# Gated one-hot rows of a dense expert tile: moved from ScalarE to GpSimd in a two-layer PEER network

**Profiler page.** How to read it: one execution, slowest core, us unless ns; L and a number is a source line. 1 busy time by engine, 2 the same in 40 slices (tenths; PEclk the granted TensorE clock), 3 DMA queues, 4 the chain that set the end, 5 groups by cost and what they waited for, 6 DMA issues and landing times.

```text
span 3583.1 us, 27058 instructions
## 1 busy us (share of the span) xinstructions
PE 2630.2 (73%) x7540; PEld 1332.6 (37%) x7540; DVE 2464.1 (69%) x5309; ACT 957.2 (27%) x2169; POOL 1867.2 (52%) x1659
## 2 busy tenths in 40 slices
PE   8999997565565465499999885666554465599996
PEld 3546773222222223444443432222222224344442
DVE  3563437787888878966655438788778878866655
ACT  2003331011136575700000211111156657400000
POOL 0001214777777775544443016777777784544442
PEclk9999999788777787599999998898877786699998
DMA  8671025999999997799999147999999997899997
GB/s 298 235 257 71 1 75 177 330 324 324 339 334 340 337 351 271 236 378 386 380 389 382 67 139 250 325 337 343 328 320 335 335 336 241 287 378 373 376 393 279
DMA packets 295942, 1044.13 MB, mean 291 GB/s; under 512 B 30336, under 2 KB 30720, under 8 KB 295424
## 3 DMA queue, kind: packets, MB, share of 16 engines
q0 software_dynamic: 231744, 847.35, 65.6%
q1 hardware_dynamic: 64064, 195.21, 14.4%
HBM read 1040.34 MB, written 2.10 MB: 291 GB/s over the span
## 4 chain that ended last, share of the span: by engine, by line
DMA 29%; PE 22%; POOL 21%; DVE 17%; issue 9%; ACT 1%; SPq 0%; DVEq 0%; ACTq 0%; POOLq 0%
POOL r L581 15%; DMA r<-peer_v,idx 11%; DMA modb<-peer_v,idx 11%; POOL modb L581 6%; DMA r<-peer_u,idx 5%; PE ps L937 3%; DVE r L1434 3%; DVE ps L1551 3%; PE ps L789 3%; DMA modb<-peer_u,idx 2%; PE ps L721 2%; PE ps L731 2%; PE ps L811 2%; PE ps L872 2%; PE ps L739 2%
## 5 line engine op out<-in xcount | busy, mean ns | idle before, releaser
L581 POOL DMA_INDIRECT r<-peer_u,idx x768 | 883.4, 1150 | 689.2 <-DVE r L1434 316.0
L1434 DVE CUSTOM_DVE_ANT_0 r<-r 128x1024 f32<-128x1024 f32 x768 | 925.6, 1223 | 356.7 <-DMA r<-peer_u,idx 351.9
L937 PE MATMUL ps<-r 128*128 128x512 f32 x680 | 421.1, 753 | 366.7 <-DMA r<-peer_v,idx 316.2
L581 POOL DMA_INDIRECT r<-peer_v,idx x340 | 395.8, 1164 | 285.5 <-DVE ps L1551 213.8
L1008 PE MATMUL ps<-r 128*128 128x512 f32 x1152 | 507.8, 596 | 13.0 <-DMA r<-peer_v 13.0
L1008 PE MATMUL ps<-modb,r 128*128 128x512 f32 x896 | 398.6, 597 | 17.4 <-DMA modb<-peer_v 17.3
L581 POOL DMA_INDIRECT modb<-peer_u,idx x256 | 315.7, 1233 | 128.4 <-issue 76.2
L1434 DVE CUSTOM_DVE_ANT_0 modb<-modb,r 128x1024 f32<-128x1024 f32 x256 | 308.2, 1223 | 85.1 <-DMA modb<-peer_u,idx 82.5
L937 PEld LDWEIGHTS ps<-r 128*128 128x128 f32 x680 | 138.4, 225 | 589.0 <-issue 465.3
L937 PE MATMUL ps<-modb,r 128*128 128x512 f32 x344 | 200.3, 712 | 210.5 <-ACT r L1157 112.9
L1008 PEld LDWEIGHTS ps<-r 128*128 128x128 f32 x1152 | 219.5, 191 | 292.8 <-issue 274.1
(11 more groups left out here) (194 smaller groups left out, 3456.6 us busy)
## 6 DMA issues: line engine op xcount, KB each, us to landing
r<-peer_v SPq DMA_DIRECT2D x144, 512.0 KB, 6.8
modb<-peer_v SPq DMA_DIRECT2D x112, 512.0 KB, 6.8
r<-w_mod POOLq DMA_DIRECT2D x20, 2048.0 KB, 8.5
r<-w_query SPq DMA_DIRECT2D x8, 2048.0 KB, 12.4
r<-w_qkv SPq DMA_DIRECT2D x6, 2048.0 KB, 11.4
r<-peer_u,idx POOLq DMA_INDIRECT x768, 6.1
r<-w_mod SPq DMA_DIRECT2D x4, 2048.0 KB, 16.0
r<-bias_in SPq DMA_DIRECT2D x3, 2048.0 KB, 11.1
```

The lines of the kernel that those rows point to most:

```text
L581: pool.indirect_dma_start(out=dst, out_offset=None, in_=table, in_offset=bass.IndirectOffsetOnAxis(ap=idx[:, t, col:col + 1], axis=0)).the ...
L937: ins = pe.matmul(ps[:, half, :], diag[:, z % 4, :], v_row[z % VS][:, half * BIG:(half + 1) * BIG], start=(z == 0), stop=(z == HK - 1), sk ...
L1434: dve.tensor_tensor_reduce(u_row[c], u_row[c], hx[t], 1.0, 0.0, ALU.mult, ALU.add, out).then_inc(u_free, 1)
```

**Starting point.**

- time, median of 3 runs: 3574.1 us (3565.07 to 3582.12)
- profiled execution: 3584.9 us, span 3583.1 us
- busy over the span: PE 73%, VectorE 69%, GpSimd 52%, ScalarE 27%
- 1160 to 1260 us (first layer, tile 0's one-hot rows): PE 51.03, VectorE 82.00, ScalarE 59.70, GpSimd 76.45 us busy, DMA share 0.93, 336 GB/s
- 2700 to 2800 us (the same in the second layer): PE 50.03, VectorE 81.09, ScalarE 60.81, GpSimd 78.09 us busy, DMA share 0.93, 335 GB/s
- ScalarE's Abs on one-hot rows: 512, first at 1044.5 us, last at 2943.9 us

**Reference program.**

```python
        s_a, i_a = lax.top_k(s[:, :, 0], PEER_TOPK)
        s_b, i_b = lax.top_k(s[:, :, 1], PEER_TOPK)
        ...
        idx = jnp.take_along_axis(cand_i, pos, axis=-1)
        g = jax.nn.softmax(top_s, axis=-1).astype(xt.dtype)
        act = jax.nn.gelu(jnp.einsum('thkd,td->thk', u_tab[idx], xt), approximate=False)
        return jnp.einsum('thk,thkd->td', g * act, v_tab[idx])
```

**Change tried.** GpSimd makes the gated one-hot rows of a, `(iota == a) * gate`, in one tensor_scalar for each token, between its gathers. ScalarE makes only the plain rows of b, `relu(1 - |b - iota|)`. PE waits for both.

```diff
+                def gates_0(g):
+
+                    if g == 0:
+                        pool.wait_ge(tr_ok, 3 * L + 1)
+                    if g >= 2:
+                        pool.wait_ge(w0_ps, NGRP * L + g - 1)
+                    for q in range(4):
+                        ins = pool.tensor_scalar(ab0[g % 2][:, 0, q, :], iota128[:], tr[0][:, 0, 4 * g + q:4 * g + q + 1],
+                                                 tr[0][:, 2, 4 * g + q:4 * g + q + 1], ALU.is_equal, ALU.mult)
+                    ins.then_inc(a0_ok, 1)
+
...
+                        if (n, k) in W0_AT:
+                            gates_0(W0_AT[n, k])
...
                     pe.wait_ge(ab0_ok, NGRP * L + g + 1)
+                    pe.wait_ge(a0_ok, NGRP * L + g + 1)
...
-                    for s in range(2):
-                        for q in range(4):
-                            ins = act.activation(ab[:, s, q, :], iota128[:], ACT.Abs, scale=-1.0,
-                                                 bias=tr[0][:, s, 4 * g + q:4 * g + q + 1])
+                    for q in range(4):
+                        ins = act.activation(ab[:, 1, q, :], iota128[:], ACT.Abs, scale=-1.0,
+                                             bias=tr[0][:, 1, 4 * g + q:4 * g + q + 1])
                     oh.step(ins)
-                    oh.step(act.activation(ab, ab, ACT.Relu, scale=-1.0, bias=ones[:, 0:1]))
-                    for q in range(4):
-                        ins = act.activation(ab[:, 0, q, :], ab[:, 0, q, :], ACT.Copy,
-                                             scale=tr[0][:, 2, 4 * g + q:4 * g + q + 1])
-                    ins.then_inc(ab0_ok, 1)
+                    act.activation(ab[:, 1], ab[:, 1], ACT.Relu, scale=-1.0, bias=ones[:, 0:1]).then_inc(ab0_ok, 1)
```

More of the change, by code:

```diff
@@ L343, in build @@
         ab0_ok = sem("ab0_ok")
+        a0_ok = sem("a0_ok")
         a1_ok = sem("a1_ok")
```

**Predicted.** The prediction took GpSimd to bound the kernel where the change acts. New instructions 164 us, less 35 slack, less 20 shorter gathers, plus 40 for contention and the second operation: about +150 us, 3720 us, range 3650 to 3820 us.

**Effect.** Run time went up by 7.2%.

The changed kernel takes 3832.2 us (median, 3820.82 to 3838.02) against 3576.4 us before: a ratio of 1.0716 (95% interval 1.0677 to 1.0754), so some 256 us more. The profiled execution took 3838.02 us, span 3836.2 us.

What follows compares the result with a forecast made beforehand.

Steps and rivals of the forecast that it cites:

- GpSimd bounds the stretch, and ScalarE doesn't: From 1080 us, 200 us: GpSimd busy 154.1 us, waiting only 2.1 us for PE; ScalarE's saved work sits mostly off the chain.
- The rival, that the DMA engines pace the gathers: In the gather stretches, new GpSimd work fits into held-up time; about 3570 us. Chances: faster by over 0.5% 3%, within 0.5% 4%.
- The length of a new instruction: GpSimd's one-hot rows: 0.642 us each, 164 us in all; contention and second operation add 0.15 us each, 40 us.
- a gather of 0.94 us against one of 1.99 us: GpSimd's row gathers: 0.94 us where VectorE is idle, up to 1.99 us while it runs dot products back to back.
- The gathers get shorter by 20 us: GpSimd's row gathers: with VectorE idle more often they shorten, by an estimated 20 us in all.
- Slack gives back 35 us: GpSimd's idle time in both stretches: about 11 us per 200 absorbs new work, some 35 us in all.
- the 11 us in 200 that were read as slack: GpSimd's idle time from 1080 us beyond fixed gaps: 9.0 us waiting for a freed u row, 2.1 us for PE.
- ScalarE loses 3.4 us of work a group: ScalarE's one-hot rows, per group of four tokens: four Abs, half the Relu and four Copies go, about 3.4 us.

**Why the direction was right and the size wrong.**

The forecast was +150 us, 3720 us with a range to 3820 us; the kernel took 3832.2 us, 256 us more than before. The main cause is GpSimd's own time: it already paced the row gathers where the change acts, and the 256 new instructions take 305 us there, 1.196 us each. Of that 1.196 us, 0.79 us is the instruction, and about 0.40 us is time in which VectorE's dot products (one for each gathered u row) hold it up. A stretch below is the part of a layer from the gather ahead of the first group of new instructions to the one behind the last; there is one in each of the two layers.

- *GpSimd bounds the stretch, and ScalarE doesn't: right.* With the GpSimd instructions added and ScalarE's work left as it was, the kernel took 3838.7 us, as slow as the change. With ScalarE's work cut alone it took 3579 us (ratio 0.9988, 0.9972 to 1.0005). In the changed kernel the chain of waits from 1080 to 1280 us consists of GpSimd's gathers, its new instructions and its gaps alone. With one new instruction in each step, not four in a row, it took 3847 us, so it is the total and not the bunching.
- *The rival, that the DMA engines pace the gathers: not so.* From 1080 to 1280 us they stood at a share of 0.93 and moved 336 GB/s before the change. With the dot products replaced by sums, the kernel before moved 384 GB/s there, at a share of 1.00. In the changed kernel the share was 0.72.
- *The length of a new instruction: the step that failed.* The forecast took 0.642 us from a one-operation tensor_scalar in attention and added one estimate of 0.15 us for the second operation and the contention with VectorE together: 0.79 us. The second operation alone is 0.19 us (least time 0.780 us with it, 0.591 us without), so the whole estimate is used up by it, and 0.79 us is the instruction without contention. The contention is 1.196 - 0.79 = 0.40 us each, over 256 instructions 104 us, about as much as the miss of 106 us. With the dot product replaced by a one-input sum of the same length, the instruction fell to 0.795 us and the cost of the change from 256 to 149.5 us.
- *The warning stood in the profile.* The prediction itself set a gather of 0.94 us against one of 1.99 us beside dot products, and VectorE was 82% busy from 1160 to 1260 us. The row that the price came from was of attention, where no such dot products run. Of the 256 new instructions, 163 overlap a dot product and take 1.41 us on average; the other 93 take 0.82 us. With sums the same split gives 0.794 us for the 180 that overlap a sum and 0.799 us for the others.
- *The gathers get shorter by 20 us: as measured* (521.3 us before and 501.4 us after in both stretches).
- *Slack gives back 35 us: too much.* Gaps and waits shrank by 23 us. Beyond the usual gap of 0.3 us, the waits for a buffer were 15 us in both stretches, and they went to zero; the other 8 us are mainly shorter gaps around a group of new instructions (0.17 us behind the group at 1180.95 us). Of the 11 us in 200 that were read as slack, the wait for PE was seven usual gaps, and only 7.4 us were more than such gaps.
- *ScalarE loses 3.4 us of work a group: too much, without effect on the sum.* With ScalarE's half alone its busy time on these rows fell by about 2.8 us a group.

Of the miss of 106 us, these account for 104 us: 102 us too little for the new instructions (306 us measured, 204 us forecast with the 0.15 us) and 12 us too much for slack, less 10 us that the rest of the program gave back.

Whether an instruction of GpSimd is held up depends on which engine started first. Two gathers of the kernel before (start, length, engine):

```profile
1192.44 0.94 POOL L581 DMA_INDIRECT modb<-peer_v,idx  x1 [0.30 <-issue]
1192.56 1.22 DVE L1434 CUSTOM_DVE_ANT_0 r<-r 128x1024 f32<-128x1024 f32 x1 [1.23 <-DMA r<-peer_u,idx]
...
1197.21 1.23 DVE L1434 CUSTOM_DVE_ANT_0 r<-r 128x1024 f32<-128x1024 f32 x1
1197.41 1.83 POOL L581 DMA_INDIRECT r<-peer_u,idx  x1 [0.30 <-issue]
```

Over that trace, 734 gathers start while a dot product runs. They take 1.40 us on average: 0.95 us when under 0.2 us of the dot product is left, and 1.95 us when 1.0 to 1.2 us is left. The 277 gathers that were under way when a dot product started take 0.96 us. The gather of 0.94 us at 1189.90 us that the prediction called one with VectorE idle is of this second kind, as a dot product starts at 1190.10 us; the length is right all the same, since the 111 gathers with VectorE really idle take 0.94 us. The new instructions behave alike: 104 start in a dot product and take 1.71 us, and 59 are under way when one starts and take 0.88 us.

A timeline of the changed kernel shows groups of four new instructions:

```profile
1180.95 3.35 POOL L615 TENSOR_SCALAR r<-iota,r 128x128 f32<-128x128 f32 x4
1180.95 0.42 DVE L1482 FIND_INDEX8 pos<-r 128x8 uint32<-128x256 f32 x1
...
1181.48 0.42 DVE L1484 MAX8 r<-r 128x8 f32<-128x256 f32 x1
...
1182.76 0.89 DVE L1491 TENSOR_TENSOR r<-poshl,iota 128x512 f32<-128x512 uint32 x1
1183.68 0.82 DVE L1494 TENSOR_TENSOR r<-r,tab 128x512 f32<-128x512 f32 x1
...
1194.81 4.51 POOL L615 TENSOR_SCALAR r<-iota,r 128x128 f32<-128x128 f32 x4
...
1195.28 1.23 DVE L1444 CUSTOM_DVE_ANT_0 r<-r 128x1024 f32<-128x1024 f32 x1 [2.55 <-DMA r<-peer_u,idx]
...
1196.59 1.30 DVE L1444 CUSTOM_DVE_ANT_0 r<-r 128x1024 f32<-128x1024 f32 x1
...
1210.53 5.11 POOL L615 TENSOR_SCALAR r<-iota,r 128x128 f32<-128x128 f32 x4
...
1212.33 1.58 DVE L1444 CUSTOM_DVE_ANT_0 r<-r 128x1024 f32<-128x1024 f32 x1 [1.38 <-DMA r<-peer_u,idx]
1213.84 1.21 DVE L1444 CUSTOM_DVE_ANT_0 r<-r 128x1024 f32<-128x1024 f32 x1
```

Four new instructions take 3.35 us beside VectorE's top-k work, and 4.51 and 5.11 us with two dot products among them. One of those dot products took 1.58 us in place of 1.22 us, so the wait can fall on either engine. It also falls on the two TENSOR_TENSOR of the top-k work, which read two tensors and took 0.89 and 0.82 us in place of 0.69 us.

The Trainium skill, page "SBUF — State Buffer", section "Who interferes with whom", says that "A DVE instruction with two SBUF inputs contends with a GpSimd instruction that reads SBUF". The runs agree with it: the new instructions read SBUF, and with the one-input sum their mean fell from 1.196 to 0.795 us.

The replacement by sums took 106 us off the cost of the change (256 to 149.5 us), but not by contention alone: two other terms nearly cancel in it. With sums, the change gets more back from waits (60 us in place of 23 us), and nothing from shorter gathers (they lengthen by 7 us, where with dot products they shorten by 20 us). In the kernel before with sums the DMA engines stood at a share of 1.00 from 1080 to 1280 us and GpSimd waited more for buffers, so there it was less clearly the pacing engine.

Replacing the dot product by a sum changes both the number of inputs and the size of the output. No run changes one of them alone. The traces speak for the inputs: in the changed kernel the 24 new instructions that overlap a MATCH_REPLACE8 (one input, and an output of the same size, up to 128x256) and no two-input instruction took 0.788 us on average and 0.810 us at most. In the kernel before with sums, 22 gathers started 0.1 to 0.5 us into a TENSOR_TENSOR of the top-k work, 0.69 us long, and still took 1.02 to 1.39 us. Six started within its first 0.05 us and took 0.94 us, and there the TENSOR_TENSOR took 0.72 to 0.76 us. The 804 gathers beside sums alone took 0.955 us at most.

**What to carry to other kernels.**

An engine at half its time over the span can be the pacing one in a stretch: here GpSimd stood at 52% over the whole, and at 95% with its gaps where the change acts. Work moved from an engine that is off the chain of waits to the one that paces it costs most of its length, however few instructions it is: here 256 us for 305 us of instructions. Price it by a row of the same engine taken beside the same neighbour: if the engine's other instructions have two lengths there, such as 0.94 and 1.99 us, expect the same of the new ones. Here both were held up by what was left of the dot product in which they started.

**What the hardware showed.**

A 128x128 float32 tensor_scalar on GpSimd took 0.591 us at least with one operation and 0.780 us with two. Beside dot products both reach over 2.5 us at worst (2.596 and 2.950 us).

A gather of 128 rows of 4 KB costs GpSimd 0.94 us and a gap of 0.3 us behind it; beside VectorE's dot products its mean in the four groups of gathers rose to 1.15 to 1.23 us over the kernel before, and the longest took 2.21 us. With the dot product replaced by a sum of the same length gathers took 0.943 us on average, and the kernel before, otherwise unchanged, took 3399 us in place of 3582 us: the dot products cost this kernel not only their own length, but also the time for which they hold up GpSimd. Beside VectorE's SCALAR_TENSOR_TENSOR, 1.29 us long, which has one of its inputs and its output in PSUM, 163 gathers of the kernel before took 0.94 us on average.

PE's matmuls on gathered v rows grew from 753 to 828 ns on average over the changed kernel, with the granted clock from 1080 to 1280 us down from 0.78 to 0.66 of full speed, while PE waited 63 us for v rows there in place of 52 us. No PE work stands in the changed kernel's chain of that stretch, so this cost nothing there.
